# The first feed-forward block's up outputs in pairs by Strassen's scheme

**Profiler page.** How to read it: one execution, slowest core, us unless ns; L and a number is a source line. 1 busy time by engine, 2 the same in 40 slices (tenths; PEclk the granted TensorE clock), 3 DMA queues, 4 the chain that set the end, 5 groups by cost and what they waited for, 6 DMA issues and landing times.

```text
span 1776.0 us, 22565 instructions
## 1 busy us (share of the span) xinstructions
PE 1754.7 (99%) x8568; PEld 1419.6 (80%) x8568; DVE 754.7 (42%) x1275; ACT 490.3 (28%) x937; POOL 1122.3 (63%) x1187
## 2 busy tenths in 40 slices
PE   8999999999999999999999999999999999999998
PEld 5776768888888887878888888777888888888887
DVE  6348666220132244262006373545433587215533
ACT  3236653210021122222014232555300222222222
POOL 6643648777777786667666665555788574444443
PEclk9999999999999999999999999999999999999999
DMA  6620022322233223222332222212223232222232
GB/s 218 209 75 28 26 70 85 106 95 95 95 98 100 99 83 120 76 80 96 96 100 74 76 75 83 72 60 72 84 95 107 72 99 100 99 95 95 95 97 70
DMA packets 48058, 162.89 MB, mean 92 GB/s; under 512 B 5614, under 2 KB 8750, under 8 KB 47696
## 3 DMA queue, kind: packets, MB, share of 16 engines
q1 hardware_dynamic: 46744, 158.28, 27.0%
q10 hardware_dynamic: 1208, 3.18, 0.6%
HBM read 158.41 MB, written 2.11 MB: 90 GB/s over the span
## 4 chain that ended last, share of the span: by engine, by line
PE 94%; DVE 3%; ACT 1%; issue 1%; DMA 0%; POOL 0%; ACTq 0%; SPq 0%; DVEq 0%; POOLq 0%
PE bank L833 92%; DVE sq_sum L1878 1%; PE bank L1251 1%; PE bank L1205 1%; DMA x_sb<-in_x 0%; DVE tmp L1883 0%; DVE merged_t L2444 0%; ACT sq L1460 0%; DVE h_lo L1941 0%; POOL w_lo_t L2541 0%; ACT att_pt L1727 0%; ACT att_l_t L1714 0%; DVE sq_parts L1911 0%; DVE x_sb L2449 0%; ACT sb_e L1786 0%
## 5 line engine op out<-in xcount | busy, mean ns | idle before, releaser
L2541 POOL TENSOR_TENSOR w_lo_t<-w_raw,w_hi_t 128x256 fp32r<-128x256 f32 (+1 forms) x892 | 821.3, 950 | 168.6 <-ACT w_hi_t L1547 150.2
L2536 POOL TENSOR_SCALAR w_hi_t<-w_raw 128x1024 fp32r<-128x1024 f32 (+1 forms) x221 | 241.5, 1093 | 429.1 <-PE bank L833 393.3
L833 PE MATMUL bank<-h_hi,w_hi_t 128*128 128x512 f32 x1044 | 418.7, 401 | 8.9 <-POOL w_lo_t L2541 8.0
L833 PE MATMUL bank<-h_hi,w_lo_t 128*128 128x512 f32 x1044 | 407.4, 390 | 0.0
L833 PE MATMUL bank<-h_lo,w_hi_t 128*128 128x512 f32 x1044 | 402.7, 389 | 0.0
L833 PEld LDWEIGHTS bank<-h_hi,w_hi_t 128*128 128x128 f32 x1044 | 197.0, 189 | 61.1 <-issue 19.2
L833 PEld LDWEIGHTS bank<-h_lo,w_hi_t 128*128 128x128 f32 x1044 | 195.8, 188 | 42.3 <-issue 1.7
L833 PEld LDWEIGHTS bank<-h_hi,w_lo_t 128*128 128x128 f32 x1044 | 197.2, 189 | 40.6 <-issue 1.2
L833 PE MATMUL bank<-hid_hi,w_hi_t 128*128 128x512 f32 (+1 forms) x454 | 172.1, 379 | 0.0
L833 PE MATMUL bank<-hid_lo,w_hi_t 128*128 128x512 f32 (+1 forms) x454 | 171.9, 379 | 0.0
L833 PE MATMUL bank<-hid_hi,w_lo_t 128*128 128x512 f32 (+1 forms) x454 | 171.9, 379 | 0.0
(11 more groups left out here) (357 smaller groups left out, 2507.2 us busy)
## 6 DMA issues: line engine op xcount, KB each, us to landing
w_raw<-in_w SPq DMA_DIRECT2D x276, 512.0 KB, 3.2
y<-in_w SPq DMA_DIRECT2D x6, 512.0 KB, 4.9
x_sb<-in_x SPq DMA_DIRECT2D x4, 512.0 KB, 7.5
x_sb<-in_x ACTq DMA_DIRECT2D x1, 1536.0 KB, 6.8
u_raw<-in_w SPq DMA_DIRECT2D x2, 512.0 KB, 5.9
toep<-table SPq DMA_DIRECT2D x4, 256.0 KB
decay<-in_decay SPq DMA_DIRECT2D x1, 1024.0 KB, 4.7
out_y<-x_sb SPq DMA_DIRECT2D x2, 512.0 KB, 2.9
```

The source lines that it names most:

```text
L833: return pe.matmul(out, lhs, rhs, start=start, stop=stop, **kw)
L2536: pool.tensor_scalar(hi[:, 0:cols], raw[:, 0:cols], 1.0, 0.0, ALU.mult, ALU.add).then_inc(*did("w_hi", i))
L2541: ins = pool.tensor_tensor(lo[:, piece], raw[:, piece], hi.bitcast(F32)[:, piece], ALU.subtract)
```

**Old kernel.**

| what | value |
| --- | --- |
| median of 3 runs | 1780.05 us (1779.59 to 1781.12) |
| profiled execution | 1777.71 us, span 1776.0 us |
| TensorE busy | 1754.7 us, 99% |
| VectorE, ScalarE, GpSimd busy | 42%, 28%, 63% |
| granted TensorE clock | 1.00 |
| stretch 385 to 467 us, down half 0 | TensorE 82.00 of 82.00 us, GpSimd 58.93 |
| stretch 328 to 385 us, up half 0 | TensorE 57.00 of 57.00 us, VectorE 16.51, ScalarE 12.64, GpSimd 43.90 |
| stretch 549 to 631 us, later half | TensorE 82.00 of 82.00 us, VectorE 21.10, ScalarE 11.28, GpSimd 64.93 |

**Task.**

```python
    x = x + y @ w_out[l]
    h2 = rms_norm(x, norm2_w[l])
    x = x + jnp.square(jax.nn.relu(h2 @ ffn_w1[l])) @ ffn_w2[l]
```

**Change tried.** The first six outputs of the first half stay as they were. The other 26 are done as 13 pairs. A pair is a product of a 1024x256 weight block and the 1024x512 input, both cut into 2x2 quarters, in Strassen's scheme in Winograd's form: seven products of quarters (4 chunks, 3 passes, 256 columns, 84 matmuls) in place of eight. The input's normalized value is written out, and its four sums T1 to T4 and three plain quarters are split once into high and low parts. For each pair VectorE makes four sums of weight quarters in four banks that are set aside, ScalarE casts their high parts and those of three plain quarters, VectorE makes the low parts of the sums and GpSimd those of the plain quarters. The ring is used in half slots and a fourth raw buffer is added. TensorE adds the products up in banks; VectorE adds between banks.

```diff
+N_ALONE = 6
     for half in range(2):
-        for c in range(half == 0, HALF1):
+        alone = range(1, N_ALONE) if half == 0 else ()
+        for c in alone:
+            if c == N_ALONE - 1:
+                put(("st_pre", ("pair", 0, N_ALONE)))
             fm(("up1", half, c))
+            run([("st_" + what,) for what, at in (("sum", 1), ("split", 2)) if c == at])
+        if half == 0:
+            put(("st_x",))
+        for c in range(N_ALONE * (half == 0), HALF1, 2):
+            lin(("pair", half, c), "pair", 2)
         down(("down1", half), HALF1, "pre")
+        if half == 0:
+            order.insert(len(order) - 1, ("st_pre", ("pair", 1, 0)))
...
+    X_OF = {Q_S2: T2, Q_S1: T1, Q_W11: X11, Q_S3: T3, Q_W12: X21, Q_S4: X22, Q_W22: T4}
+    BANK_OF = {Q_S2: "b", Q_S1: "c", Q_W11: "a", Q_S3: "d", Q_W12: "a", Q_S4: "c", Q_W22: "d"}
...
+            elif stage == "pair":
+                name = step[1]
+                for m in range(7):
+                    x, spot = X_OF[m], (name, BANK_OF[m])
+                    out = (take(spot) if m < 4 else ps(spot))[:, 0:T // 2]
+                    pe.wait_ge(*after("st_lo" if m in (Q_S1, Q_S2, Q_S3, Q_S4) else "w_lo", name, m))
+                    if m == Q_W12:
+                        pe.wait_ge(*after("st_u2", name))
+                    elif m == Q_S4:
+                        pe.wait_ge(*after("st_q", name))
+                    elif m == Q_W22:
+                        pe.wait_ge(*after("st_c22", name))
+                    if name == PAIR_LIST[0]:
+                        pe.wait_ge(*after("st_xlo", x[0] and 1 + (x[1] == RIGHT) if isinstance(x, tuple) else ("t", x)))
+                    wh, wl = quarter(name, m)
+                    for k in range(4):
+                        wsl = slice(k * P, (k + 1) * P)
+                        xh, xl = x_quarter(k, x)
+                        last = mm3(out, wh[:, wsl], wl[:, wsl], xh, xl, k == 0 and m < 4, k == 3, skip_group_check=True)
...
+            for old, new in zip(pairs, pairs[1:]):
+                sum_hi(new, 2)
+                sum_hi(new, 1)
+                raw_hi(new, Q_W11)
+                sum_hi(new, 3)
+                pair_c11(old)
+                raw_hi(new, Q_W12)
+                sum_hi(new, 4)
+                pair_left(old)
+                pair_p6(new)
+                raw_hi(new, Q_W22)
+                pair_right(old)
...
+            for old, new in zip(pairs, pairs[1:]):
+                if old != pairs[0]:
+                    sums(new, (1, 2, 3))
+                sum_lo(old, 4)
+                if old == PAIR_LIST[0]:
+                    x_lo(1)
+                sums(new, (4,))
+                pair_inner(old)
+                if old == PAIR_LIST[0]:
+                    x_lo(2)
+                    hidden_low(0, N_ALONE - 1)
+                sum_lo(new, 2)
+                sum_lo(new, 1)
+                pair_c22(old)
+                sum_lo(new, 3)
+                pair_c12(old)
+                pair_c21(old)
...
+            if stage == "st_norm":
+                own("st_r")
+                for c in range(KD):
+                    dve.scalar_tensor_tensor(out=h_norm[:, c], in0=x_sb[:, c], scalar=col("norm2", c), in1=s_bank[(0, 4)][:],
+                                             op0=ALU.mult, op1=ALU.mult).then_inc(*did("st_h", c))
+            elif stage == "st_sum":
+                own("st_h", KD - 1)
+                x11, x12, x21, x22 = [h_norm[:, c0:c0 + 4, side] for c0 in (0, 4) for side in (LEFT, RIGHT)]
+                for t, a0, a1 in ((T1, x12, x11), (T3, x22, x12), (T2, x22, t_sum[T1]), (T4, x21, t_sum[T2])):
+                    if t in (T2, T4):
+                        own("st_t", {T2: T1, T4: T2}[t])
+                    dve.tensor_tensor(t_sum[t], a0, a1, ALU.subtract).then_inc(*did("st_t", t))
+            elif stage == "st_split":
+                for t in (T1, T2, T3, T4):
+                    own("st_xhi", ("t", t))
+                    dve.tensor_tensor(t_hl[1][t], t_sum[t], t_hl[0][t].bitcast(F32), ALU.subtract).then_inc(*did("st_xlo", ("t", t)))
+            elif stage == "st_pre":
+                sums(step[1], (1, 2, 3, 4))
+                for s in (2, 1, 3):
+                    sum_lo(step[1], s)
+                sums(PAIR_LIST[PAIR_LIST.index(step[1]) + 1], (1, 2, 3))
+                if step[1] == PAIR_LIST[0]:
+                    hidden_low(0, N_ALONE - 2)
+            elif stage == "st_x":
+                x_lo(0)
...
+            since += 1
+            if n and PAIR_SLOT[i] is not None and since in (2, 3):
+                hidden_low(PAIR_SLOT[i], since - 2)
```

More of the change, by code:

```diff
@@ L351, with place_weights, place_raw @@
     SPLIT.insert(SPLIT.index(SLOTS[name][0]), early)
-RINGED = [i for i in SPLIT if i not in (EXTRA, FOURTH, LATE)]
-RING = {i: n % SPL for n, i in enumerate(RINGED)}
-RING[EXTRA], RING[FOURTH], RING[LATE] = SPL, SPL + 1, SPL + 2
-BEHIND = {i: RINGED[n - SPL] for n, i in enumerate(RINGED) if n >= SPL}
+PAIRS = {SLOTS[step[1]][0]: step[1] for step in ORDER if step[0] == "pair"}
+PAIR_LIST = list(PAIRS.values())
+PHASES = {pre[1]: [p for p in PAIR_LIST if p[1] == pre[1][1]] for pre in ORDER if pre[0] == "st_pre"}
+PHASE_OF = {p: pre for pre, pairs in PHASES.items() for p in pairs}
+PAIRED = {(p[1], p[2] + e) for p in PAIR_LIST for e in range(2)}
+RING, BEHIND = {}, {}
+def place_weights():
+    on, at = [(0, None)] * (2 * SPL), 0
+    for n, i in enumerate(SPLIT):
+        if i in (EXTRA, FOURTH, LATE) or i - 1 in PAIRS:
+            continue
+        units = [(PAIRS[i], m) for m in range(7)] if i in PAIRS else [i]
+        size = 1 if i in PAIRS else 2
+        for m, unit in enumerate(units):
+            at = (at + at % size) % (2 * SPL)
+            before = max(on[at:at + size], key=lambda x: x[0])[1]
+            if before is not None:
+                BEHIND[unit] = before
+            RING[unit] = at // size
+            on[at:at + size] = [(8 * n + m + 1, unit)] * size
+            at = (at + size) % (2 * SPL)
+place_weights()
+RING[EXTRA], RING[FOURTH], RING[LATE] = SPL, SPL + 1, SPL + 2
+RAW_AT, RAW_USE, RAW_BEHIND = {}, {}, {}
+def place_raw():
+    free, users = list(range(RAW)), [[] for _ in range(RAW + 1)]
+    for i in SPLIT:
+        paired = i in PAIRS or i - 1 in PAIRS
+        if paired and RAW not in free:
+            free.insert(0, RAW)
+        elif not paired and RAW in free:
+            free.remove(RAW)
+        b = free.pop(0)
+        free.append(b)
+        if users[b]:
+            RAW_BEHIND[i] = users[b][-1]
+        users[b].append(i)
+        RAW_AT[i], RAW_USE[i] = b, len(users[b])
+place_raw()
+PAIR_SLOT, done = {}, None
+for i in SPLIT:
+    done = PAIRS.get(i, done)
+    PAIR_SLOT[i] = done
 NW = 3
@@ L366 @@
             LAST_USE[SLOTS[name][0]] = n
+    elif step[0] == "pair":
+        LAST_USE.update({(step[1], m): n for m in range(7)})
     elif step[0] == "down":
@@ L428, in _program @@
         C.sem[name] = ctx.enter_context(nc.semaphore(name))
-    for s in range(RAW):
+    for s in range(RAW + 1):
         C.sem[f"w_landed{s}"] = ctx.enter_context(nc.semaphore(f"w_landed{s}"))
@@ L555, in _program @@
     area.close()
+    pairing = ExitStack()
+    x_norm, x_sums = [[pairing.enter_context(nc.sbuf_tensor(n, [P, k, T], F32)) for n, k in
+                       (("up to " + name, N_ALONE), (name, HALF1 - N_ALONE))][1] for name in ("x_norm", "x_sums")]
+    pairing.close()
     hid1 = [area.enter_context(nc.sbuf_tensor(n, [P, HALF1, T], F32R)) for n in ("hid1_hi", "hid1_lo")]
@@ L627, in _program, with raw, landed, quarter @@
     u_of["n2"] = u_of["pre_u"] = ([u2_hi[:, c] for c in range(KD)], u2_lo)
+    def raw(i):
+        return w_more[:] if RAW_AT[i] == RAW else w_raw[:, RAW_AT[i]]
+    def landed(i):
+        return C.sem[f"w_landed{RAW_AT[i]}"], 16 * RAW_USE[i]
+    def quarter(name, m):
+        at = RING[(name, m)]
+        half = slice(at % 2 * 512, at % 2 * 512 + 512)
+        return w_ring[0][:, at // 2, half], w_ring[1][:, at // 2, half]
+    Q_S2, Q_S1, Q_W11, Q_S3, Q_W12, Q_S4, Q_W22 = range(7)
+    Q_OF_S = {1: Q_S1, 2: Q_S2, 3: Q_S3, 4: Q_S4}
+    s_bank, s_free = {}, {}
+    def s_of(name, s):
+        return s_bank[(name[1], s)][:]
+    in_rows = lambda t: t.rearrange("p a (b n) -> p (a b) n", b=2)
+    t_hl = [[in_rows(t[:, 2 * n:2 * n + 2]) for n in range(4)] for t in (h_hi, h_lo)]
+    h_norm = x_norm
+    t_sum = [in_rows(x_sums[:, 2 * n:2 * n + 2]) for n in range(4)]
+    T1, T2, T3, T4 = range(4)
+    u2_t, q_t, p6_t = [tmp[:, n // 2, halves_t[n % 2]] for n in range(3)]
+    def x_quarter(k, which):
+        if which in (T1, T2, T3, T4):
+            return t_hl[0][which][:, k], t_hl[1][which][:, k]
+        c0, side = which
+        return u2_hi[:, c0 + k, side], u2_lo[c0 + k][:, side]
+    X11, X21, X22 = (0, LEFT), (4, LEFT), (4, RIGHT)
+    X_OF = {Q_S2: T2, Q_S1: T1, Q_W11: X11, Q_S3: T3, Q_W12: X21, Q_S4: X22, Q_W22: T4}
```

(174 more changed lines are left out.)

100 lines of the change are left out of this document (82 added, 18 removed).

**Effect.** Change in run time: +0.22%.

The kernel with the change takes 1783.33 us in the median of 20 runs (1781.79 to 1786.30), the kernel before 1779.49 us beside it: a ratio of 1.0022, 95% interval 1.0015 to 1.0028, so it is 2.7 to 5.0 us slower. The profiled execution has a span of 1780.2 us (1776.0 before); 0.8 us of that difference arose ahead of the stretch that changes (its second single output starts at 304.46 us, before at 303.69), and the stretch from there to the end of the second down half is 3.15 us longer (345.87 us against 342.72). The profiled execution (1782.27 us, granted clock 0.999 over its whole length) is one of the quicker ones: over the 20 runs that clock was 0.995 to 0.999, and the six runs at 0.995 or 0.996 took 1784.3 us in the mean, the six at 0.999 1782.1 us.

A forecast was written before the change was run, and what follows sets the result against it. TensorE, never idle from 297 to 662 us, was taken to bound the changed stretch: 1780 - 10 (pairs) + 2 (steady waits) + 9 (entry) + 1 (leaving the pairs) = 1782 us, range 1773 to 1791.

The forecast's parts named there:

- Short matmuls give part of the eighth back: Thirteen pairs: 84 matmuls 0.12 us apart (10.1 us) replace 48 at 0.23 us (10.9 us), saving about 0.8 us each, 10 us.
- Waits of 2 us over all steady pairs: Steady pairs: ScalarE about 9 us and VectorE about 8 us per pair, under 10.1 us but close and chained; 2 us allowed.
- Entry 5 to 14 us, likely 9: After the root: VectorE's 24 to 31 us of preparation starts the first pair at 331; products then wait, likely 9 us.
- the two rates assumed for a pass of 1,024 columns: VectorE's sums and splits at the entry: 1.3 us each at the short rate, about 2 us beside a busy GpSimd.
- About 1 us where the down layer takes over: Leaving the pairs: low parts queued behind GpSimd's weight splits cost perhaps 1 us.
- The strongest way to the other side: VectorE runs the entry at its short rate, pairs hold 10.1 us, entry costs 5 us: 1775 us; no separate chance given.

**Why the prediction was right in its sum and range, and short in one term.**

The main cause of the measured outcome is the entry to the pairs. VectorE has to write the normalized input, its sums and splits and the first weight sums between the root of the norm (305.4 us) and the first pair (due at 331.7 us), and isn't done; TensorE loses 12.1 us there, and the 13 pairs give only 10.4 us back. With the input's sums (on VectorE and ScalarE) and most of its plain low parts left out, and the order on VectorE changed in one place, the same matmuls and weight work made a kernel 0.27% faster than the one before (1774.36 us against 1779.27, interval 0.17 to 0.36%), where the whole change is 0.22% slower.

The prediction's steps, one by one:

- *Short matmuls give part of the eighth back; 0.8 us saved per pair, 10 us in all.* Right: 256-column matmuls start 0.12 us apart, a pair takes 10.08 us in place of 10.88, thirteen pairs save 10.4 us. By columns alone 1.36 us a pair would have been expected.
- *Waits of 2 us over all steady pairs, since ScalarE with 9 us of work and VectorE with 8 us come close to the pair's length.* Too much: after the first pair there is no wait between the pairs at all. From 482 to 562 us, eight pairs, TensorE is busy 80.50 of 80.50 us, with ScalarE at 57.6 us and VectorE at 52.8, which is 7.2 and 6.6 us a pair.
- *Entry 5 to 14 us, likely 9, because VectorE needs 24 to 31 us from the root to its first pair and the splits of the plain quarters delay the later products.* The mechanism was right, and this is the term that was mis-sized: 12.1 us, that is 4.3 us ahead of the first pair, 1.8, 2.3 and 1.8 us between its products, 0.5 us of small delays and 1.5 us of a lower clock. VectorE's length came out as forecast: its first low part was ready at 335.8 us, 30.4 us behind the start of the root, but only some 26 us of that was work, and the rest was waiting for ScalarE. Of the two rates assumed for a pass of 1,024 columns (1.3 us, and 2 us beside a busy GpSimd) both occurred: the splits took 1.22 us each while GpSimd was idle, the sums 1.23 to 2.06 us beside it. Not in the prediction were the clock, and the crossing of the queue to ScalarE and back: VectorE, idle for 3.2 us until the root and its copy into a bank were there, waited 1.8 us more for the sums' high parts, and the chain ahead of the fifth product of the first pair goes from VectorE's drain of the last single output through ScalarE's square and casts back to VectorE.
- *About 1 us where the down layer takes over.* Measured 1.4 us: 0.5 us ahead of each of the two down halves, where GpSimd's low part of the first down slot ends 0.1 us before TensorE starts (in the first half it began at 391.73 us and took 2.84 us), and 0.2 us more within each half (87.26 and 87.29 us against 87.04).

The sum of the measured terms is -10.4 + 12.1 + 1.4 = +3.1 us in the profiled executions, where the runs show +3.8 us (2.7 to 5.0). That 1782 us came within 1.3 us of the measured 1783.33 is in part luck: 2 us of waits that did not come stand against 3.1 us of entry that were missing. Nor did the chances tell the direction: faster by over 0.2%, within 0.2% and slower had 0.28, 0.37 and 0.35, and the measured 0.22% (0.15 to 0.28%) lies on the border of the last two. The strongest way to the other side, an entry of only 5 us and 1775 us, did not come about, though in part VectorE did run at its short rate: the hand-overs and the sums beside GpSimd were not in it.

How much of the entry is the amount of work and how much its order? With two more single outputs, which give VectorE 10.9 us more, the kernel took 1779.84 us, even with the one before; with two fewer 1786.89 us. Leaving out the four input sums with their splits gave 1778.95 us, leaving out most of the plain quarters' low parts 1778.85 us: each part alone brings about 4.4 us, and both together, with one change of order, 9.0 us. Placing the second pair's sums behind the first pair's splits, with eight single outputs, gave 1779.19 us: the waits changed their places (from 3.3 to 1.2 us ahead of the third product, from nothing to 2.3 us ahead of the second pair). That one order is no cure; whether another is, or splits on another engine, was not tried. GpSimd was idle from 323.16 to 336.21 us, in the middle of the entry.

**What to carry to other kernels.**

A scheme that trades multiplications for sums moves work from the bottleneck engine to others; price its steady state by the distance between the starts of matmuls of the new size, and price its entry by itself, as a queue: list what each helper engine must finish before the first new product, in its order, with the hand-overs to the other engines, against the time at which the bottleneck gets there. The saving grows with the number of rounds and the entry is paid once: thirteen rounds at 0.8 us did not pay for an entry of 12 us. And where a wait leaves TensorE idle for some microseconds, add what the lower clock costs behind it.

**What the runs showed of the hardware that was not expected.**

A wait on TensorE was paid for twice. In the kernel after, behind 4.12 us of idle time, the granted clock was 0.51 (the 1.2 GHz level) and matmuls of 256 columns started 0.21 us apart instead of 0.12; 16 of them cost 1.5 us. In the other kernels that kept at least part of the entry's work it was 0.50 behind a wait of 10.6 us (four single outputs), 3.3 us (eight), 3.2 us (without the input's sums) and 4.3 us (without most of the plain quarters' low parts). With eight single outputs and the second pair's sums placed later on VectorE it fell to 0.50 though no wait was longer than 2.3 us, behind waits of 1.2, 1.7 and 2.3 us within some 12 us. With both parts left out, where the longest wait was 1.8 us, it stayed at 1.00 over the first two pairs. The Trainium skill says in "TensorE: Matmul & The Clock Gate", section "What's actually happening", that the array's clock is gated to half when the engine has been idle and released when it is busy. The traces agree, with the two levels 1.00 and 0.50 to 0.51.

The length of a wait alone does not decide it. Ahead of the changed code all eight profiles have the same wait of 2.2 us near 235 us, and the clock fell to 0.50 there in three of them and not in the other five. Windows there, of the kernel after and of the one with eight single outputs and the other order:

```profile
235.00:238.00 3.00, 3.00 (x28) 2.15 (x30) 2.90 (x7) 0.00 (x0) 2.14 (x4) 1.00 0.32 124
235.00:238.00 3.00, 3.00 (x13) 2.02 (x13) 2.90 (x7) 0.00 (x0) 2.12 (x4) 0.50 0.29 119
```

Such falls make part of the scatter between runs of one kernel: the mean granted clock of a whole run was 0.9974 over the 20 runs of the kernel after, 0.9990 over the ten with both parts of the entry left out, and 0.9988 and 0.9992 in two sets of runs (25 and 19) of the kernel before. The entry's waits thus seem to cost more in the middle run than the 1.5 us of the profiled one; where in those runs the clock fell, no trace shows.

A matmul of this kind has a fixed part. From 256 to 512 columns the distance between starts grows from 0.12 to 0.2267 us, 0.1067 us for 256 columns, which is one column per period of 2.4 GHz; 0.0133 us is left over in either case. At the lower clock 256 columns took 0.2133 us (15 distances from 336.21 to 339.41 us), just one column per period of 1.2 GHz, with nothing left over.

VectorE and GpSimd slow each other when VectorE reads two operands from SBUF. Timeline of GpSimd in the kernel after:

```profile
311.36 2.83 POOL L2929 TENSOR_TENSOR w_lo_t<-w_raw,w_hi_t 128x256 fp32r<-128x256 f32 x4
...
317.02 6.14 POOL L2929 TENSOR_TENSOR w_lo_t<-w_raw,w_hi_t 128x256 fp32r<-128x256 f32 x4
...
336.21 1.28 POOL L2877 TENSOR_TENSOR w_lo_t<-w_raw,w_hi_t 128x512 fp32r<-128x512 f32 x1 [13.05 <-ACT w_hi_t L1708]
```

Four low parts took 2.83 us, and 6.14 us beside VectorE's sums of the input (314.80 to 321.36 us), whose operands both lie in SBUF. The three of these sums that fell beside GpSimd cost VectorE 1.64 to 2.06 us each. The same four sums took 1.22 or 1.23 us each in the kernel with four single outputs, where GpSimd was idle: 4.76 us against 6.56, so 1.8 us of VectorE's queue ahead of the first pair is this slowdown. The splits of the same size took 1.22 us when GpSimd sat idle for 13 us behind a cast of ScalarE, and about 1.75 us with eight single outputs, where it did not. VectorE's passes over the normalized input, which read one of their two large operands from a bank, took 0.74 us with GpSimd busy or idle, and GpSimd's low parts kept their 0.74 us each beside them. The Trainium skill's page "SBUF — State Buffer", section "SBUF: two separate sides", says that the two share a pair of ports that one of them holds for a whole instruction, VectorE when it has two SBUF inputs. The trace agrees in that both were slower together beside two SBUF operands and neither was beside one.
